# An encoder's attention scores and output projections: tall products first in each score group, and weight pieces of four row tiles by 512 columns

## What was changed

In each score group all products over 128 rows are issued first, for all heads, and then all products over 64 rows. The `start` flag, which begins a bank's sums anew, moves to the first product in each bank. A piece of WO or WX becomes 512 rows by 512 columns (four row tiles by 512), so each piece needs 24 matmuls of 512 columns for 48 of 256; its loads and its layout in the ring follow, and so do the places at which PE waits for its inputs.

```diff
+                    elif name[0] == "W":
+                        w, j = where[name[:2]][0], int(name[2])
+                        load(g % SLOTS, by_half(cut(RAW, g)),
+                             w[layer][j % 2 * HALF:(j % 2 + 1) * HALF, j // 2 * HALF:(j // 2 + 1) * HALF]
+                             .rearrange("(t p) n -> p t n", p=P))
...
-                def await_outputs(b, t):
-
-                    if name == "WO0" and t % 4 == 0:
-                        taken(f"Y{'AB'[t // 4]}{b}", layer)
-                    elif name == "WX0" and b == 0 and t % 2 == 0:
-                        taken(f"OX{t // 2}", layer)
-
-                c = slice((j % 2) * 256, (j % 2) * 256 + 256)
-                dsts = [PS[:, 2 * (j // 2) + b, c] for b in range(TB)]
-                for last in rows_product(dsts, FIRST[layer] + PIECE_AT[name], XTH, XTL, await_outputs):
+                WH, WL = [by_half(w) for w in parts(FIRST[layer] + PIECE_AT[name])]
+                first = j % 2 * (KT // 2)
+                for b in range(TB):
+                    r = slice(b * P, (b + 1) * P)
+                    for i in range(KT // 2):
+                        t = first + i
+                        if name in ("WO0", "WO1") and i == 0:
+                            taken(f"Y{'AB'[j]}{b}", layer)
+                        elif name in ("WX0", "WX1") and b == 0 and t % 2 == 0:
+                            taken(f"OX{t // 2}", layer)
+                        last = mm3(PS[:, 2 * (j // 2) + b, :], XTH[:, t, r], XTL[:, t, r], WH[:, i, :], WL[:, i, :],
+                                   t == 0, t == KT - 1)
                     last.then_inc(acc_ready.sem, 1)
...
-                for i in range(2 * H_A):
-                    h, m = i // 2, i % 2
-                    r = slice(64 * m, 64 * m + 64)
-                    S = score(group, m * H_A + h)
-                    mm(S, QK[r, M_QA + h, b * P:(b + 1) * P], QK[r, M_KA + h, 0:n],
-                       start=True, stop=False)
-                    last = mm(S, slopeI[:, 2 * h, :], dist[:, 2 * P - n:], start=False, stop=True)
+                for h in range(H_A):
+                    for m in range(2):
+                        mm(score(group, m * H_A + h), slopeI[:, 2 * h, :], dist[:, 2 * P - n:],
+                           start=(h % 2 == 0 if b == 1 else h == 0), stop=False)
+                for h in range(H_A):
+                    for m in range(2):
+                        r = slice(64 * m, 64 * m + 64)
+                        last = mm(score(group, m * H_A + h), QK[r, M_QA + h, b * P:(b + 1) * P],
+                                  QK[r, M_KA + h, 0:n], start=False, stop=(h % 2 == 1 if b == 1 else h == H_A - 1))
                 made(last)
...
                 for h in range(H_B):
                     S = score(group, place(h, H_B))
+                    for k in range(b + 1):
+                        mm(S[:, k * P:(k + 1) * P], HK[:, b - k, h, :], flip8[:], start=(h < 2 and k == 0), stop=False)
+                    mm(S[:, b * P:n], idenb[:], maskB[:], start=False, stop=False)
+                for h in range(H_B):
                     r = slice(64 * (h % 2), 64 * (h % 2) + 64)
-                    mm(S, QK[r, M_QB + h // 2, b * P:(b + 1) * P], QK[r, M_KB + h // 2, 0:n],
-                       start=True, stop=False)
-                    for k in range(b + 1):
-                        mm(S[:, k * P:(k + 1) * P], HK[:, b - k, h, :], flip8[:], start=False, stop=False)
-                    last = mm(S[:, b * P:n], idenb[:], maskB[:], start=False, stop=True)
+                    last = mm(score(group, place(h, H_B)), QK[r, M_QB + h // 2, b * P:(b + 1) * P],
+                              QK[r, M_KB + h // 2, 0:n], start=False, stop=(h > 1))
                 made(last)
```

More of the change, by code:

```diff
@@ L545, in by_tiles, with by_half @@
             return ap.rearrange("p (t n) -> p t n", t=KT)
+        def by_half(ap):
+            return ap.rearrange("p (t n) -> p t n", t=KT // 2)
         def by_rows(ap):
@@ L615, in columns_of @@
                 return w[0, e][rows, bass.ds(j * FE, FE)].rearrange("(t p) n -> p t n", p=P)
-            def by_half(ap):
-                return ap.rearrange("p (t n) -> p t n", t=KT // 2)
             def load1(c, e, k, j):
@@ L874, in project_turned, with rows_product @@
                 ready(last)
-            def rows_product(dsts, g, XH, XL, await_act=None):
+            def rows_product(dsts, g, XH, XL):
                 WH, WL = [by_tiles(w) for w in parts(g)]
@@ L883, in rows_product @@
                     for t in range(KT):
-                        if await_act:
-                            await_act(b, t)
                         last = mm3(dsts[b], XH[:, t, r], XL[:, t, r], WH[:, t, :], WL[:, t, :], t == 0, t == KT - 1)
@@ L993, in scores_c @@
                     S = score(group, place(h, H_C))
+                    mm(S, slopeI[:, 2 * h + 1, :], dist[:, 2 * P - n:], start=(h < 2), stop=False)
+                    mm(S, idenb[:], chosen_keys, start=False, stop=False)
+                for h in range(H_C):
                     r = slice(64 * (h % 2), 64 * (h % 2) + 64)
[L995 to L998, removed]
+                    last = mm(score(group, place(h, H_C)), QK[r, M_QC + h // 2, b * P:(b + 1) * P],
+                              QK[r, M_KC + h // 2, 0:n], start=False, stop=(h > 1))
                 made(last)
```

## What the kernel has to compute

```python
def block(args):                                  # _diff_attention, "A": 4 heads, 2 maps each
    sc = jnp.einsum('bqhmd,bkhmd->bhmqk', qb, ka).astype(jnp.float32) * scale
    sc = sc - slopes[None, :, None, None, None] * dist
    sc = jnp.where(_chunk_allowed(qpos, kpos), sc, NEG_INF)
...
    sc = jnp.einsum('bcqhd,bckhd->bchqk', qc, kband).astype(jnp.float32) * DH_B ** -0.5
    sc = sc + bias[None, None]                    # _band_attention, "B": 4 heads
...
    sc = jnp.einsum('bqhd,bqkhd->bhqk', qb, kg).astype(jnp.float32) * DH_C ** -0.5
    sc = sc - slopes[None, :, None, None] * dist[:, None]   # _dsa_attention, "C": 4 heads, chosen keys
...
    mix = [diffattn_A | bandattn_B | dsa_C](h) @ w_out[l]    # 1024 x 1024
    h = _layer_norm(ALPHA * h + mix, ln1_g[l], ln1_b[l])
    xa = _mem_cross_attention(h, mem, wq, wk, wv, wo)        # ends in o @ wo, 1024 x 1024
    h = _layer_norm(ALPHA * h + xa, ln2_g[l], ln2_b[l])
    f = _swiglu(...) if l % 2 == 0 else _moe(...)            # 8 experts, top 2
    h = _layer_norm(ALPHA * h + f, ln3_g[l], ln3_b[l])
```

## The kernel as it stood

| | |
|---|---|
| median of 3 runs | 1831.53 us (1829.72 to 1835.28) |
| the profiled execution | 1827.22 us, of which the span from its first to its last instruction is 1825.0 us |
| PE (matmul) busy | 1752.5 us, 96% of the span |
| VectorE busy | 1339.4 us, 73% |
| ScalarE busy | 1032.1 us, 57% |
| mean DMA rate | 258 GB/s |
| the chain that ended last | PE 93%, DVE 3%, ACT 2%, issue 1%, DMA 1% |

### One profiled run, no edit

How to read it: one execution, slowest core, us unless ns; L and a number is a source line. 1 busy time by engine, 2 the same in 40 slices (tenths; PEclk the granted TensorE clock), 3 DMA queues, 4 the chain that set the end, 5 groups by cost and what they waited for, 6 DMA issues and landing times.

```text
span 1825.0 us, 25458 instructions
## 1 busy us (share of the span) xinstructions
PE 1752.5 (96%) x9985; PEld 1511.0 (83%) x9985; DVE 1339.4 (73%) x1153; ACT 1032.1 (57%) x909; POOL 36.3 (2%) x73
## 2 busy tenths in 40 slices
PE   6999998999989999989999999999999999999995
PEld 6788998999887899978888888878878788788784
DVE  4655646544475456479888888888898888988984
ACT  4344434433344434438776767767677777677671
POOL 3000000000010000000000000000000000000000
PEclk9899999999998999979999999999999999999998
DMA  8342553655543335339999989999999999899982
GB/s 255 119 138 79 172 168 101 218 188 184 168 150 97 114 125 186 128 135 370 395 370 353 377 310 366 371 346 376 335 348 366 363 353 379 312 369 376 335 332 94
DMA packets 250848, 470.88 MB, mean 258 GB/s; under 512 B 9666, under 2 KB 101924, under 8 KB 250772
## 3 DMA queue, kind: packets, MB, share of 16 engines
q1 hardware_dynamic: 248436, 462.03, 71.4%
q0 software_dynamic: 2336, 7.78, 1.6%
HBM read 468.60 MB, written 1.06 MB: 257 GB/s over the span
## 4 chain that ended last, share of the span: by engine, by line
PE 93%; DVE 3%; ACT 2%; issue 1%; DMA 1%; SPq 0%; POOL 0%; DVEq 0%; POOLq 0%; ACTq 0%
PE PS L769 16%; PE PS L770 16%; PE PS L771 16%; PE PS L1214 11%; PE PS L1215 11%; PE PS L1219 11%; PE PS L765 3%; PE PS L1257 2%; PE PS L962 1%; PE PS L1199 1%; PE PS L1060 1%; PE PS L1009 1%; PE PS L1048 1%; ACT SPH L1429 1%; PE PS L980 0%
## 5 line engine op out<-in xcount | busy, mean ns | idle before, releaser
L1718 DVE TENSOR_TENSOR SPL<-RAW,SPH 128x2048 fp32r<-128x2048 f32 (+2 forms) x105 | 233.8, 2229 | 157.8 <-ACT SPH L1429 157.3
L1214 PE MATMUL PS<-SPH,XGH 128*128 128x512 f32 x672 | 269.8, 401 | 0.0
L1215 PE MATMUL PS<-SPL,XGH 128*128 128x512 f32 x672 | 262.3, 390 | 0.0
L1429 ACT ACTIVATE SPH<-RAW 128x2048 fp32r<-128x2048 f32 (+2 forms) x105 | 195.3, 1864 | 85.2 <-PE PS L771 76.2
L769 PE MATMUL PS<-XTH,SPH 128*128 128x256 f32 x816 | 234.4, 287 | 3.5 <-DVE XTL L1718 2.1
L770 PE MATMUL PS<-XTL,SPH 128*128 128x256 f32 x816 | 232.5, 285 | 0.0
L771 PE MATMUL PS<-XTH,SPL 128*128 128x256 f32 x816 | 232.3, 285 | 0.0
L1219 PE MATMUL PS<-SPH,XGL 128*128 128x512 f32 x672 | 180.0, 390 | 0.0
L769 PEld LDWEIGHTS PS<-XTH,SPH 128*128 128x128 f32 x816 | 158.5, 194 | 6.0 <-DVE XTL L1718 2.9
L770 PEld LDWEIGHTS PS<-XTL,SPH 128*128 128x128 f32 x816 | 158.4, 194 | 0.4
L771 PEld LDWEIGHTS PS<-XTH,SPL 128*128 128x128 f32 x816 | 158.2, 194 | 0.0
(11 more groups left out here) (269 smaller groups left out, 3743.9 us busy)
## 6 DMA issues: line engine op xcount, KB each, us to landing
R1a_flat<-in_moe_w_dram SPq DMA_DIRECT2D x56, 1024.0 KB, 7.2
R1b_flat<-in_moe_w_dram SPq DMA_DIRECT2D x56, 1024.0 KB, 7.2
R3a_flat<-in_moe_w_dram SPq DMA_DIRECT2D x56, 1024.0 KB, 7.1
R3b<-in_moe_w_dram SPq DMA_DIRECT2D x56, 1024.0 KB, 7.6
R2a<-in_moe_w_dram SPq DMA_DIRECT2D x56, 1024.0 KB, 7.5
R2b<-in_moe_w_dram SPq DMA_DIRECT2D x56, 1024.0 KB, 7.7
RAW<-in_ffn_w_dram SPq DMA_DIRECT2D x33, 1024.0 KB, 5.3
RAW<-in_w_in_dram SPq DMA_DIRECT2D x28, 1024.0 KB, 5.2
```

Source lines behind the costliest of these rows:

```text
L1214: mm(dst, XGH[:, t, s], WH[:, i, :], start=(t == 0), stop=False)
L1215: mm(dst, XGH[:, t, s], WL[:, i, :], start=False, stop=False)
L1429: return a.activation(dst, src, ACT.Copy)
L1718: return v.tensor_tensor(dst, src, hi, ALU.subtract)
```

## Forecast, written ahead of the run

PE was taken to bound the kernel, 93% of the span hanging on it. Scores 38.0 plus output projections 4.3 made 42.3 us off 1827.22, so 1784.9, or 1789.2 for the median; own range 1783 to 1796, chance 0.75.

## Measured

Run time went down by 2.6%.

The change takes 1783.07 us (median of 4 runs, 1782.94 to 1783.77), beside 1830.62 us for the kernel before on the same chip (4 runs, 1829.67 to 1835.28): a ratio of 0.9738, with a 95% interval of 0.9724 to 0.9753. The profiled execution took 1782.98 us, its span 1780.9 us instead of 1825.0, so the spans differ by 44.1 us and the medians by 47.6.

The account below looks back on a forecast made before the run.

Parts of the forecast that it names:

- The lost time is paid at each change of height: Score groups: switching between 64-row and 128-row products costs time; 0.3 us charged per group for one pair of changes.
- The clock's part: Score groups and QB: clock assumed 1.00 throughout, where A1 had 0.51; it fell after A0, thought under half busy.
- rival 1: A1: the clock still falls there, A1 twice as long; +9.0 us, 1798.2; chance 0.08.
- the second rival: Score groups: weight loads show between 128-row products, 0.10 us for each of 40 per layer; +8.0 us, 1797.2; chance 0.04.
- rival 3: Score groups: QK products don't run side by side, so each costs 0.22 or 0.43 us; +9.4 us, 1798.6; chance 0.06.
- rival 4: Behind B0 to C1: ScalarE or VectorE takes over; at most +12.3 us, 1801.5; chance 0.04.
- the sign named: New idle time of PE before TA2 or OA0 would show ScalarE or VectorE taking over; no size given.
- A0's work by the prediction's prices: Old A0: work put at 8 x 0.29 of 4.58 us, called less than half its time, hence the clock's fall.
- their 38.0: All score groups and QB, both layers: 38.0 us saved by the new order at full clock.
- the pieces: WO and WX output projections: 14 of 16 pieces save 0.31 us each by wider matmuls, 4.3 us together.
- the profile's sum of 42.3: Whole kernel: scores and output projections together save 42.3 us off the profiled execution's 1827.22, giving 1784.9.
- the median of the runs stands 4.31 above that execution, so I say 1789.2: Whole kernel: the old gap of 4.31 us between median and profiled execution is added to 1784.9, giving 1789.2.

Follow-up runs that it names:

- the first experiments: New pieces alone, new score order alone, and the change with QK by row half, each against the kernel before: ratios 0.997, 0.9775, 0.9769.
- the second set: The change itself run again, unaltered, beside two further steps: median 1783.28 us of five runs, ratio 0.9739 to the kernel before.

## Looking back

### Why the prediction was right

The mechanism held step by step. "The lost time is paid at each change of height" stands by the groups' times, by B0, where the type doesn't change with the height, and by the run with the short products first. The clock's part, that it fell behind A0's old order and would not fall behind the new one, stands by the two kernels that change one A group: that was the risk named as rival 1, and A0 in the new order was enough to hold the level even through the old A1. The loads hide between tall products: steps of 0.055 us, where the second rival would have shown 0.17. By the Trainium skill's rule ("TensorE: Matmul & The Clock Gate", Part 3, What overlaps and what doesn't) they would not; the trace disagrees with it here, and agrees with the same page's Part 2 (step 1). QK products run side by side (rival 3), and nothing took over behind B1 and C1 (rival 4): ScalarE, which had 0.55 us to spare ahead of VA1's last matmul, has 0.74 after, and PE's waits ahead of TA2 and OA0, the sign named, are 0.73 and 0.89 us where they were 0.86 and 0.89. One reading was off without bearing on the sum: A0's work by the prediction's prices, 8 x 0.29 = 2.32 of 4.58 us, is a little over half of its time and not less.

Sizes were off in three terms. The bf16 products cost 0.055 and 0.11 us where I took 0.07 and 0.12 from neighbours between height changes, which makes most of the 1.0 us that the scores gave above their 38.0; the pieces gave 4.2 for 4.3. So the profile's sum of 42.3 stood at 44.1, and 1784.9 at 1782.98.

The step that failed is the last one, "the median of the runs stands 4.31 above that execution, so I say 1789.2". The measured 1783.07 is 6.1 us lower, just inside the forecast's own range from 1783. The step carried a distance over that belongs to the kernel before. Its profiled execution is at the low end: 1827.22 us is below each of the 19 runs of it beside the first experiments, which went from 1827.84 us to 1834.67, with mean clocks from 0.977 to 0.973. Part of that scatter lay in the very stage that the change removes. In the pieces-alone kernel, whose scores are those of before, the two A0 to QB stretches took

```profile
64.98:89.28 24.30, 24.30 (x96) 15.75 (x97) 8.75 (x14) 4.70 (x17) 0.00 (x0) 0.65 0.18 55
553.43:577.66 24.23, 24.23 (x96) 15.53 (x97) 8.80 (x13) 5.90 (x18) 0.00 (x0) 0.65 0.18 51
```

and in its variant with narrow matmuls 24.27 and 24.23; 22.87 in layer 0 of the profiled execution of before, where the clock held through A0, was 1.4 us of luck with the clock. The other 2.9 of the 4.31 I did not trace. In the change the stretch took 10.38 us in both profiled executions. Its own runs still scatter by some 4 us (clocks 0.988 to 0.983 in the second set), but the first profiled one stood 0.1 us below their median and not 4.31.

Rival 3's price was wrong too, though it didn't come about: taken away, the side-by-side order cost 3.0 us in the groups and by the medians 5.0 in all, not 9.4, since PE still pairs what is up to about four matmuls apart.

### What to carry to other kernels

Where products over 64 and over 128 rows share an accumulation, group them by height: the sums commute, and each pair of changes cost 0.24 to 0.3 us here, as much as the longest of these products (0.055 to 0.24) or more. A thin stretch can also be paid for behind itself, as here, where the clock fell under the next group: look for the cause in what PE did ahead of the slow rows, not in them. And check where the profiled execution lies among the runs before carrying its distance to the median over, above all when the change removes what makes them differ.

### What the runs showed of the hardware

PE started 64-row matmuls of one row half ahead of earlier ones of the other half: in B0 with four of the one half issued first, both halves were at work within 0.02 us and the eight took the same 0.65 us. The Trainium skill ("TensorE: Matmul & The Clock Gate", Part 3, What overlaps and what doesn't) states that matmuls start and end strictly in program order; these records don't fit that, and the time that was not lost in B and C speaks against it as well.

A tall bf16 product by 128 columns with a stationary operand of its own was issued each 0.055 us, though the record of each load is 0.10 us long.
